# First stage of a two-layer diffusion block: modulation, token splits and value tiles rearranged, on eight cores

**Trace summary.** The page is one execution under the profiler, slowest core; times in us unless marked ns, Lnnn a source line. Parts: engine busy times, 40 slices in busy tenths (PEclk is TensorE's granted clock), DMA queues, the critical chain, the costliest instruction groups (busy, mean ns, idle before and its releaser), DMA issues.

```text
span 518.9 us, 8078 instructions; the slowest of 8 cores (514.1 to 518.9 us)
## 1 busy us (share of the span) xinstructions
PE 478.2 (92%) x3204; PEld 445.3 (86%) x3204; DVE 340.9 (66%) x456; ACT 258.7 (50%) x476; POOL 140.4 (27%) x110
## 2 busy tenths in 40 slices
PE   2298999998999999999999999999998979999993
PEld 2287999887889889889989979989988969999992
DVE  0366765479779669688578788575571552677944
ACT  2466763244634435535425534443563846576642
POOL 0667341011321011231111151111013035655123
PEclk9998898997989999998999998999997988899897
DMA  7987891130393110385020356020194555557401
GB/s 173 342 305 258 246 348 69 49 154 1 125 325 118 36 47 2 123 253 194 1 81 2 123 173 225 9 82 0 42 311 156 167 159 165 191 172 205 160 2 40
DMA packets 21205, 73.09 MB, mean 141 GB/s; under 512 B 2736, under 2 KB 4144, under 8 KB 21040
## 3 DMA queue, kind: packets, MB, share of 16 engines
q1 hardware_dynamic: 21168, 72.58, 42.8%
HBM read 72.05 MB, written 0.52 MB: 140 GB/s over the span
## 4 chain that ended last, share of the span: by engine, by line
PE 74%; DVE 8%; issue 6%; ACT 5%; POOL 4%; DMA 2%; SPq 0%; POOLq 0%; DVEq 0%; ACTq 0%
PE keep_ps L330 21%; PE keep_ps L321 16%; PE keep_ps L1144 15%; PE keep_ps L370 7%; PE keep_ps L338 6%; PE keep_ps L402 4%; DMA at_unit<-in_w_shift 2%; POOL at_straight L762 2%; PE keep_ps L391 2%; PE keep_ps L1232 1%; PE keep_ps L1147 1%; POOL at_turned L762 1%; DVE at_prob L833 1%; DVE at_straight L799 1%; DVE at_weight L825 1%
## 5 line engine op out<-in xcount | busy, mean ns | idle before, releaser
L330 PE MATMUL keep_ps<-at_wv_hi,at_h_hi 128*128 128x256 f32 x320 | 94.5, 295 | 0.0
L330 PE MATMUL keep_ps<-at_wv_lo,at_h_hi 128*128 128x256 f32 x320 | 93.3, 291 | 0.0
L330 PE MATMUL keep_ps<-at_wv_hi,at_h_lo 128*128 128x256 f32 x320 | 93.1, 291 | 0.0
L621 ACT ACTIVATE at_prob<-keep_ps,at_peak 79x1280 f32<-79x1280 f32 x32 | 42.5, 1327 | 82.1 <-DVE at_peak L816 46.6
L816 DVE TENSOR_REDUCE at_peak<-keep_ps 79x1 f32<-79x1280 f32 x32 | 47.5, 1485 | 50.7 <-PE keep_ps L370 50.7
L330 PEld LDWEIGHTS keep_ps<-at_wv_hi,at_h_hi 128*128 128x128 f32 x320 | 64.7, 202 | 0.7
L330 PEld LDWEIGHTS keep_ps<-at_wv_hi,at_h_lo 128*128 128x128 f32 x320 | 65.2, 204 | 0.0
L330 PEld LDWEIGHTS keep_ps<-at_wv_lo,at_h_hi 128*128 128x128 f32 x320 | 64.6, 202 | 0.0
L741 POOL TENSOR_SCALAR at_prob<-at_prob,at_weight 79x1280 f32<-79x1280 f32 x16 | 21.4, 1336 | 155.6 <-DVE at_weight L825 155.2
L1144 PE MATMUL keep_ps<-cf_h,cf_unit 128*128 128x158 f32 (+1 forms) x384 | 56.2, 310 | 3.7 <-ACT cf_h L1320 3.7
L1144 PEld LDWEIGHTS keep_ps<-cf_h,cf_unit 128*128 128x128 f32 x384 | 55.0, 208 | 3.9 <-issue 3.9
(11 more groups left out here) (187 smaller groups left out, 896.7 us busy)
## 6 DMA issues: line engine op xcount, KB each, us to landing
cf_unit<-in_w_f SPq DMA_DIRECT2D x40, 512.0 KB, 4.5
at_unit<-in_mod_t SPq DMA_DIRECT2D x32, 512.0 KB, 7.5
at_unit<-in_w_f SPq DMA_DIRECT2D x16, 512.0 KB, 4.2
st_xs<-in_x_t SPq DMA_DIRECT2D x8, 640.0 KB, 7.1
at_unit<-in_w_scale SPq DMA_DIRECT2D x8, 512.0 KB, 7.9
at_unit<-in_w_shift SPq DMA_DIRECT2D x8, 512.0 KB, 9.4
at_kv_raw<-in_w_k SPq DMA_DIRECT2D x8, 512.0 KB, 8.6
at_kv_raw<-in_w_v SPq DMA_DIRECT2D x8, 512.0 KB, 4.9
```

Source lines behind the costliest of these rows:

```text
L330: last = nc.tensor.matmul(out, h[:, kt, tok], w[:, kt // 4, cols], start=(kt == 0 and part == 0), stop=(kt == KT - 1 and part == 2))
L621: nc.scalar.activation(prob_of(g, s), score_banks(g, s), ACT.Exp, bias=peak[0:QROWS, s:s + 1], accum_out=total[0:QROWS, s:s + 1]).then_inc ...
```

**Old kernel.**

| | before |
|---|---|
| time, three runs | 515.96, 518.10, 549.22 us; median 518.1 us |
| the profiled execution, span of the slowest core | 518.9 us (cores: 514.1 to 518.9 us) |
| TensorE matmul busy | 478.2 us, 92% |
| VectorE busy | 340.9 us, 66% |
| ScalarE busy | 258.7 us, 50% |
| GpSimd busy | 140.4 us, 27% |
| HBM read | 72.05 MB, 140 GB/s over the span |
| mean granted TensorE clock, each core | 0.927 to 0.937 |

**Reference program.**

```python
D_MODEL = 1024; SEQ = 1024; CTX_LEN = 256; ATT_HEADS = 8; ATT_DK = 64; ATT_DV = 128   # float32, batch 1

silu_c, silu_cc = jax.nn.silu(c), jax.nn.silu(c_ctx)
...
# layer 0
shift, scale, gate = jnp.split(silu_c @ mod_w[0] + mod_b[0], 3, axis=-1)
h = x * (1 + scale[:, None, :]) + shift[:, None, :]
cshift, cscale, cgate = jnp.split(silu_cc @ mod_w[0] + mod_b[0], 3, axis=-1)
hc = ctx * (1 + cscale) + cshift
...
w_q, w_k, w_v, w_z = jnp.split(w_in, [...], axis=1)
q = apply_rope((h @ w_q).reshape(B, L, ATT_HEADS, 2, ATT_DK), cos, sin)
k = apply_rope((h @ w_k).reshape(B, L, ATT_HEADS, 2, ATT_DK), cos, sin)
v = (h @ w_v).reshape(B, L, ATT_HEADS, ATT_DV)
z = h @ w_z
kc, vc = hc @ w_k, hc @ w_v                       # context keys and values
# per head: two softmax maps over latent + context keys, their difference times v
a = p[:, :, 0] - lam * p[:, :, 1]
o = rms_norm(a @ v, subln_g) * (1.0 - lambda_init)
out = (o * jax.nn.silu(z)) @ w_out
x = layer_norm(ALPHA * x + gate * out, ln_g[0], ln_b[0])
# layer 1: the Conformer convolution module on x, with the same residual form
```

**Modification.**

- The token tiles get a whole buffer (`x_in_place`), which lies in the memory of `h_lo`: VectorE writes the low part over the modulated tokens. Token loads wait for the modulation of the tile four steps back.
- The first 16 weight units go through ten slots, later ones through five.
- The rows `c` and `c_ctx` are loaded once instead of to every partition; TensorE spreads each by a matmul with a row of the constant 1/128, and ScalarE applies SiLU with a scale of 128.
- Both shift sums are made on VectorE. GpSimd and ScalarE drop their part.
- A key step comes before the next scale product. Each step takes six value tiles, two in a bank; a matmul of zeros opens the three banks. Tiles 6 and 7 follow after the first queries, tiles 8 and 9 inside head 0 of the pipeline, and the first gate product moves ahead of head 0. The early gates are copied first and get one SiLU together.

```diff
 def attention(nc, io, keep, ps, sems):
-    RING = 5
-    XS = 3
+    RING = UNIT_RING          # 5, with EARLY_RING = 5
+    XS = 4
+    slot_of = [n % (RING + EARLY_RING) if n < FIRST_UNITS else (n - FIRST_UNITS) % RING for n in range(len(UNITS))]
...
         h_hi = m.sb("h_hi", [P, KT, LT], F32R)
+        with ExitStack() as early:
+            x_in_place = Memory(nc, early, "sx").sb("x", [P, KT, LT])
         h_lo = m.sb("h_lo", [P, KT, LT], F32R)
...
-            xs = e.sb("xs", [P, XS, LT])
+            early_unit = e.sb("early_unit", [P, EARLY_RING, D])
+            nought = e.sb("nought", [P, BANK], F32R)
...
     def on_sync(sp):
         sp.dma_start(c_cols[:], io["c_cols"]).then_inc(c_in, 16)
+        for row, name, came in ((raw_row[0], "c", row_in), (raw_row[1], "c_ctx", ctx_in)):
+            sp.dma_start(row, io[name]).then_inc(came, 16)
         for kt in range(KT):
             load_unit(("first", kt, 1))
-            if kt == 0:
-                for row, name, came in ((row_c, "c", row_in), (row_ctx, "c_ctx", ctx_in)):
-                    sp.dma_start(row, io[name].partition_broadcast(P).rearrange("p a n -> p (a n)")
-                                 ).then_inc(came, 16)
             load_unit(("first", kt, 0))
-            if kt >= XS:
-                sp.wait_ge(h_lo_done, kt - XS + 1)
-            sp.dma_start(xs[:, kt % XS, :], io["x_t"][kt]).then_inc(x_in[kt % XS], 16)
+            if kt >= XS:
+                sp.wait_ge(h_done, 2 * (kt - XS) + 2)
+            sp.dma_start(x_in_place[:, kt, :], io["x_t"][kt]).then_inc(x_in[kt % XS], 16)
...
     def on_tensor(pe):
+        pe.wait_ge(set_done, 1)
+        for row, came, banks in ((raw_row[0], row_in, (6, 7)), (raw_row[1], ctx_in, (0, 1))):
+            pe.wait_ge(came, 16)
+            for n, bank in enumerate(banks):
+                last = nc.tensor.matmul(ps[:, bank, :], mean_w[0:1, :], row[:, n * BANK:(n + 1) * BANK], start=True, stop=True)
+            last.then_inc(row_spread, 1)
         pe.wait_ge(c_done, 1)
         scale(0)
+        pe.wait_ge(mod_ready, 1)
+        scale(1)
         for kt in range(KT):
-            for ahead in ((1, 2) if kt == 0 else (kt + 2,)):
-                if ahead < KT:
-                    pe.wait_ge(mod_ready, 2 * ahead - 1)
-                    scale(ahead)
             pe.wait_ge(h_hi_done, kt + 1)
             pe.wait_ge(h_lo_done, kt + 1)
...
             last = key_step(kt)
+            if kt + 2 < KT:
+                pe.wait_ge(mod_ready, 2 * kt + 3)
+                scale(kt + 2)
+            if kt == 0:
+                pe.wait_ge(row_done, 2)
+                pe.wait_ge(set_done, 6)
+                for bank in STEP_BANKS:
+                    nc.tensor.matmul(ps[:, bank, :], nought[:, 0:P], nought[:], start=True, stop=False)
             if kt % 4 == 0:
                 pe.wait_ge(kv_lo, kt // 4 + 2)
-            for tile in range(VHALF - 1):
-                value_step(kt, tile, ps[:, value_banks[tile], 0:PAIR])
-        pe.wait_ge(mod_ready, 2 * KT)
-        for kt in range(KT):
-            last = value_step(kt, VHALF - 1, ps[:, value_banks[VHALF - 1], 0:PAIR])
+            for tile, bank in STEP_TILES:
+                last = value_step(kt, tile, ps[:, bank, tile % 2 * PAIR:(tile % 2 + 1) * PAIR], False, tile % 2 == 1)
         last.then_inc(v_ready, 3)
-        pe.wait_ge(set_done, 4)
         queries(0)
-        for f in range(3):
-            values(1, f)
+        rest_of_values(6, 1).then_inc(v_ready, 1)
+        early_z(0)
...
             if h == 1:
-                attend(g, lambda: early_z(0), lambda: early_z(1), lambda: early_z(2))
+                attend(g, lambda: early_z(1), last_values, lambda: early_z(2))
...
     def on_scalar(act):
-        for row, came in ((row_c, row_in), (row_ctx, ctx_in)):
-            act.wait_ge(came, 16)
-            nc.scalar.activation(row, row, ACT.Silu).then_inc(row_done, 1)
+        for n, (row, bank) in enumerate(((row_c, 6), (row_ctx, 0))):
+            act.wait_ge(row_spread, n + 1)
+            nc.scalar.activation(row.rearrange("p (b n) -> p b n", b=2), ps[:, bank:bank + 2, :], ACT.Silu,
+                                 scale=float(DV)).then_inc(row_done, 1)
+        split_high(("k", 0))
         for kt in range(KT):
-            act.wait_ge(ctx_mul, kt + 1)
-            nc.scalar.activation(ctx_product[kt % 2], ctx_product[kt % 2], ACT.Copy,
-                                 accum_out=shift[:, kt, 1:2]).then_inc(ctx_sums, 1)
-            if kt in (0, 1, 3):
-                split_high(KV[(kt + 1) // 2])
...
+            if kt in (0, 2):
+                split_high(("v", 0, kt // 2))
...
     def on_gpsimd(pool):
-            nc.gpsimd.tensor_mul(ctx_product[kt % 2], unit_tile(("first", kt, 0)), row_ctx).then_inc(ctx_mul, 1)
+        for u in (("k", 0), ("v", 0, 0), ("v", 0, 1)):
+            split_low(u)
...
     def on_vector(dve):
         for kt in range(KT):
             wait_unit(dve, ("first", kt, 0))
-            nc.vector.scalar_tensor_tensor(out=shift_scratch, in0=unit_tile(("first", kt, 0)), scalar=1.0, in1=row_c,
-                                           op0=ALU.mult, op1=ALU.mult,
-                                           accum_out=shift[:, kt, 0:1]).then_inc(shift_sums, 1)
+            for a, (row, scratch) in enumerate(((row_c, shift_scratch), (row_ctx, straight[:]))):
+                if kt == 0:
+                    dve.wait_ge(row_done, a + 1)
+                nc.vector.scalar_tensor_tensor(out=scratch, in0=unit_tile(("first", kt, 0)), scalar=1.0, in1=row,
+                                               op0=ALU.mult, op1=ALU.mult,
+                                               accum_out=shift[:, kt, a:a + 1]).then_inc(shift_sums, 1)
...
-            dve.wait_ge(ctx_sums, kt + 1)
```

More of the change, by code:

```diff
@@ L60 @@
 LATE_Z = HEADS - EARLY_Z
+UNIT_RING, EARLY_RING = 5, 5
+FIRST_UNITS = 2 * KT
+STEP_TILES = ((0, 0), (1, 0), (2, 6), (3, 6), (4, 7), (5, 7))
+STEP_BANKS = (0, 6, 7)
 LAST_Z = [(), (3,), (4,), (5, 6, 7)]
@@ L124, in attention @@
     UNITS, KV = unit_order(), kv_order()
-    RING = 5
-    XS = 3
+    RING = UNIT_RING
+    XS = 4
     at_unit = {u: n for n, u in enumerate(UNITS)}
+    slot_of = [n % (RING + EARLY_RING) if n < FIRST_UNITS else (n - FIRST_UNITS) % RING for n in range(len(UNITS))]
+    turn_of = [slot_of[:n].count(slot_of[n]) for n in range(len(UNITS))]
+    before_in_slot = [max([i for i in range(n) if slot_of[i] == slot_of[n]], default=None) for n in range(len(UNITS))]
     at_kv = {u: n for n, u in enumerate(KV)}
@@ L177, in attention @@
         shift_scratch = v[:, D // PAIR:2 * D // PAIR, :].rearrange("p a n -> p (a n)")
-        ctx_product = [straight[:], turned[:, 0:D]]
+        blank = v[:, 2 * D // PAIR:2 * D // PAIR + 2, :].rearrange("p a n -> p (a n)")
+        raw_row = [straight[0:1, :], turned[0:1, 0:D]]
         z_s = turned
@@ L183, in attention @@
         unit_in = [m.sem(f"unit_in{n}") for n in range(RING)]
-        keep.unit_in, keep.unit_loads = unit_in, [len(UNITS[n::RING]) for n in range(RING)]
+        early_in = [m.sem(f"early_in{n}") for n in range(EARLY_RING)]
+        keep.unit_in = early_in + unit_in
+        keep.unit_loads = [slot_of.count(n) for n in [*range(RING, RING + EARLY_RING), *range(RING)]]
         kv_in = [m.sem(f"kv_in{n}") for n in range(2)]
         x_in = [m.sem(f"x_in{n}") for n in range(XS)]
-        (set_done, c_done, row_done, scale_sums, shift_sums, ctx_mul, ctx_sums, mod_used, mod_ready, h_done, h_hi_done,
-         h_lo_done, win_done, kv_hi, kv_lo) = m.sems("set_done c_done row_done scale_sums shift_sums ctx_mul ctx_sums mod_used "
+        (set_done, c_done, row_spread, row_done, scale_sums, shift_sums, mod_used, mod_ready, h_done, h_hi_done,
+         h_lo_done, win_done, kv_hi, kv_lo) = m.sems("set_done c_done row_spread row_done scale_sums shift_sums mod_used "
                                                      "mod_ready h_done h_hi_done h_lo_done win_done kv_hi kv_lo")
@@ L199, in attention @@
             "t_ready t_copied_act t_copied_dve pv_step sq_done mean_ready std_done rms_done normed")
-        z_ready, z_done, late_silu, early_gated, gated, last_gated = m.sems(
-            "z_ready z_done late_silu early_gated gated last_gated")
+        z_ready, z_done, early_silu, late_silu, early_gated, gated, last_gated = m.sems(
+            "z_ready z_done early_silu late_silu early_gated gated last_gated")
         gate_done = m.sem("gate_done")
@@ L206, in unit_tile, with unit_came @@
         def unit_tile(u):
-            return unit[:, at_unit[u] % RING, :]
+            slot = slot_of[at_unit[u]]
+            return unit[:, slot, :] if slot < RING else early_unit[:, slot - RING, :]
+        def unit_came(u):
+            slot = slot_of[at_unit[u]]
+            return unit_in[slot] if slot < RING else early_in[slot - RING]
         def wait_last_unit(eng, slot):
-            last = UNITS[slot::RING][-1]
```

(88 more changed lines are left out.)

25 lines of the change are left out of this document (9 added, 16 removed).

**After the run.** Change in run time: +2.5%.

| | before | after |
|---|---|---|
| median (range) of 5 runs | 518.07 us (515.96 to 549.22) | 530.78 us (528.71 to 553.73) |
| ratio | | 1.0253, 95% interval 1.0207 to 1.03: slower |
| profiled execution, cores | 514.1 to 518.9 us | 505.5 to 527.3 us |
| mean granted clock, cores | 0.927 to 0.937 | 0.891 to 0.952 |
| ScalarE busy, GpSimd busy (slowest core) | 258.7, 140.4 us | 250.1, 118.6 us |

The account below looks back on a forecast made before the run. TensorE, starved before by late loads and waits on other engines, becomes the longest part of each key step (6.0 us). Scores start near 84 instead of 93.8 us; some 8 of these 10 us stay: 510 us, range 502 to 518.

Parts of the forecast that it names:

- The first stage: Up to head 0's scores: first key step at 20 us, keys end near 66 us, scores start near 84 us.
- The time at the lower level of the clock: In the first stage: 3 us added to its sum for TensorE running at the lower clock.
- The gain that stays: Of the 10 us earlier scores, some 8 us stay after head 0 takes two value tiles (6.1 us) less one gate product (2.6 us).
- The wait ahead of the scores: Between last key and scores: the rotary chain takes about 18 us, TensorE's filler about 13 us, so a wait opens.
- The way to slower: First stage: TensorE stays at lower clock, steps over 10 us instead of 6, 540 us; slower by over 2% had chance 0.07.

**Why the prediction was wrong.**

The main cause of the measured outcome: the change lets TensorE stand 5.4 us ahead of head 0's scores, and after that stop pairs of neighbouring cores are held at a granted clock of 0.81 for some 160 us. A pair with such a stretch, which on the two chips of these counts shows as a mean clock below 0.935, is called caught here. The launch ends with its slowest core, so the earlier first stage is lost to the caught ones. In the profiled execution cores 3 and 6 have the same program and end at 527.3 and 505.5 us, with mean clocks of 0.891 and 0.951. That the stop raises the share of caught pairs was shown on two chips that have such stretches: the changed kernel had 25 of 56 pairs of cores caught, the kernel before 6 of 68, the changed kernel with its last two value tiles moved into the stop 2 of 48 (medians of 510.2 and 508.4 us instead of 520.2 and 519.7 us). The other direction was shown on one of them: the kernel before with a stop of 5.8 us added had 11 of 20 caught and took 535.3 us instead of 514.5 us.

This stretch takes the gain away, but it isn't the whole of the 2.5%. In the profiled execution cores 4 and 5 had it alone and ended at 514.0 and 517.3 us, about where the kernel before ends (518.1 us). The other 10 us of core 3 go with a second stretch, of 82 us, which begins 6 us after the clock has come back from a wait of 3.7 us at the start of layer 1. The kernel before has that wait too, and no experiment touched it, so the cause of the second stretch is not shown.

Step by step:

- **The first stage, right.** Forecast were a first key step at 20 us, the last keys at 66 us and the scores at 84 us; measured 20.9, 67.2 and 84.5 us. VectorE's shift products fell from as much as 3.41 us to 1.23 us once GpSimd was quiet. With the context products put back on GpSimd, and their sums on ScalarE, the product took 3.40 us again and the kernel 535.5 us, against 517.8 us of a variant with them on VectorE and with the stop told of above filled (same chip). The Trainium skill, "SBUF — State Buffer", section "Who interferes with whom", says that an operation of VectorE with two inputs from SBUF and one of GpSimd that reads SBUF exclude each other; the 3.40 against 1.23 us agree.
- **The time at the lower level of the clock, too small.** 3 us were set aside. The first key step took 3.54 us (1.74 us later), the scale product after it 3.20 us (1.68 us), the first value tiles 3.84 us (2.15 us): 5.0 us more in this one step (the matmuls of zeros between them took 1.49 us). The full steps from 39 us on took 5.6 instead of 6.0 us, which made up for most of it.
- **The gain that stays, somewhat too large.** 8 us were forecast. The undisturbed cores (mean clock 0.965 or more) end at 497.4 us in the changed kernel and at 503.2 us in the one before, on the same two chips: 5.8 us. Of the 9.3 us by which the scores start earlier, the other 3.5 us are, by estimate, what head 0 got: two value tiles (48 matmuls, 6.1 us at the 15.25 us that 120 of them took in the kernel before) less one gate product (2.6 us). The forecast had let idle time in head 0 take part of these 3.5 us. No run shows this part by itself.
- **The wait ahead of the scores, seen but priced as lost time only.** This is the step that failed. The wait of about 5 us was forecast and came (5.4 us). In itself it costs nothing in the end: with the stop filled the undisturbed cores end at 496.9 us, against 497.4 us with it. What it does to the clock of the next 160 us was put at nothing in the sum, and it decides: a caught pair ends near 517 us when the other pairs end near 497 us. With the stop filled the kernel took 510.2 and 508.4 us on these two chips; that this is near the forecast of 510 us says little, as the forecast started from 518.1 us and the kernel before took 522.9 and 514.5 us there.
- **The way to slower, in the wrong place.** The rival was a TensorE at its lower level through the first stage, kept there by the narrow scale products: 540 us. From 34 us on the first stage ran at a granted clock of 1.00 on seven of eight cores, scale products and all. The clock was lost after the stage.

The Trainium skill, "TensorE: Matmul & The Clock Gate", Part 1, describes a peak-current limiter that sets a whole die to 13/16 of the clock and holds it while the load lasts. The level agrees (0.81). The reach and the length don't: here pairs of cores were caught while the other pair of the die ran at 1.00 under the same load, and on core 3 the stretch ended at 256 us, after 163 us, with TensorE busy 10 of 10 us from 250 to 260 us. The measurement decides.

What stays open. First, the chip: one of three showed 0.81 in pulses, mostly of 15 us on half of its cores and shorter on the others, in every kernel profiled on it, two showed long stretches or none. On that one the changed kernel itself wasn't run; the variants with the stop filled took 517.8 us and 516.7 us there against 523.3 us of the kernel before, 1.1% and 1.3% less. Second, the size: side by side on the two chips with long stretches the changed kernel took 520.2 against 522.9 us and 519.7 against 514.5 us, so it lies between 0.5% below and 1.0% above the kernel before. So the slowdown of 2.5% was not measured again. It needs the second stretch of 82 us on the slowest pair. The mean clock near 0.89 that goes with it came in four of the five runs there and in 1 of 14 runs later. Why it came there isn't known; the profile of the kernel before showed pulses, so it isn't known either whether both kernels were timed on one chip. Third, why this stop: all 22 stretches of about 80 us or more in the profiles began 3 to 10 us after the clock had come back from 0.50, but most such returns brought none. In head 0 the kernel with the stop filled waits 4.1 us for a copy of VectorE, the clock falls to 0.50 there too, and no stretch followed in its two profiles from these chips. Whether the length of a stop decides, or that all cores stop at about the same time, was not tested. Fourth, the filling with matmuls that nobody reads could be measured only on the chip with pulses; that the place of the two value tiles has no part in it rests on the stop added to the kernel before, where none was moved, on one chip.

**What to carry to other kernels.**

When an earlier stage gets faster, look for the place where TensorE now runs dry on all cores, and try to fill it with work that is due later anyway: two value tiles moved ahead by one stage were worth 10 to 11 us on the two chips with long stretches, though the wait they filled was 5.4 us and cost the undisturbed cores nothing. Read the clock and the span of every core before explaining a time: a kernel can be faster on most of its cores and slower as a launch. Compare variants only in runs of the same chip, and count how often cores are caught beside the medians.

**What the runs showed of the hardware.**

- The granted clock of 0.81 comes to two neighbouring cores (2 and 3, 4 and 5, ...) at the same moment, while the other pair of the die may run at 1.00: in the profile of the changed kernel cores 2 and 3 fell to it at 92.4 and 92.6 us, when cores 0 and 1 stayed at 1.00.
- Its form differed between the three chips. On the first it came in pulses, on four of the cores mostly of 15 us, on the other four mostly of 4 to 12 us (pairs with mean clocks between 0.91 and 0.97). On the two others the profiles show stretches of about 160 us or none; the pairs had mean clocks near 0.98, 0.95, 0.92 or 0.89. Stretches of about 80 us stand only in the profile of the changed kernel's first measurement, with 0.95 for a pair that had one and 0.89 for a pair that had one of each length.
- A stop of TensorE of 5.8 us added to the kernel before cost more than itself: 8.2 us on the chip with pulses, 20.8 us on one with long stretches, and 7.6 us on the undisturbed cores there, where the matmuls after the restart took 0.63 us instead of 0.39 us.
